# Output product, norm and first query of a second transformer block, one token block at a time

## The diff under test

The first output slot is computed as before. The other three are computed for the first token block, then for the second one, with the second block's slots put between steps of the first block's norm, query and choice. Norm, shift and first query run per block, in two separate PSUM banks. Sums of squares no longer go through GpSimd. The last slot's tiles get homes of their own (`last_hi`, `last_lo`, in the place of part of `small`), and its lower parts go to VectorE. The first gather additionally waits for the second block's spread. The diff's core:

```diff
-    if weight_slot(S_PLE + 2) <= n < weight_slot(S_OUT2 + 2):
+    if weight_slot(S_PLE + 2) <= n < weight_slot(S_OUT2 + 2) or n == weight_slot(S_OUT2 + 3):
...
+        last_tiles = 2 * weight_slot(S_OUT2 + 3)
+
+        def hi_home(tile):
+
+            if tile < last_tiles:
+                return whi[:, tile % TILES, :]
+            return last_hi[:, tile - last_tiles, :]
...
+        norm_banks = (4, 7)
...
-            residual(S_OUT2, 6, 5, opened=first_banks)
+            def out_block(j, b, halves=(0, 1)):
+
+                n = S_OUT2 + j
+                if b == 0:
+                    bank(n)
+                else:
+                    pe.wait_ge(S("first_added"), j)
+                for t in halves:
+                    hi, lo = split_tile(2 * weight_slot(n) + t)
+                    to = pair(n % BANKS)[:, t, of_block(b)]
+                    for k in range(C):
+                        mm(to, hi[:, k, :], nh[:, k, of_block(b)], start=(k == 0), stop=False)
+                        mm(to, lo[:, k, :], nh[:, k, of_block(b)], start=False, stop=False)
+                    for k in range(C):
+                        last = mm(to, hi[:, k, :], nl[:, k, of_block(b)], start=False, stop=(k == C - 1))
+                if 1 in halves:
+                    last.then_inc(S("out_blocks"), 1)
+
+            def block_sums(b, chunks):
+
+                for c in chunks:
+                    pe.wait_ge(S("squared"), 5 * C + 1 + (3 * b + c // 2 if c >= 2 else 0))
+                    last = mm(ps[:, norm_banks[b], 0:P], sq[:, c, of_block(b)], ones[:, :], start=(c == 0),
+                              stop=(c == C - 1))
+                if C - 1 in chunks:
+                    last.then_inc(S("sum_ready"), 1)
+
+            def block_spread(b):
+
+                pe.wait_ge(S("root_inverted"), 6 + b)
+                nc.tensor.transpose(ps[:, norm_banks[b], T:T + P], rinv[:, b:b + 1].to_broadcast([P, P]), ident
+                                    ).then_inc(S("spread"), 1)
+
+            first_banks = (5, S_PQ % BANKS)
+            features(S_OUT2, split_at=6)
+            out_block(1, 0)
+            block_sums(0, (0, 1))
+            out_block(2, 0)
+            block_sums(0, (2, 3))
+            out_block(3, 0)
+            block_sums(0, (4, 5))
+            open_sums(first_banks[0])
+            out_block(1, 1, (0,))
+            block_sums(0, (6, 7))
+            out_block(1, 1, (1,))
+            block_spread(0)
...
-            def first_query():
+            def first_query(b):
 
                 w = query_weights(0)
-                for b in range(TB):
-                    cols = slice(b * P, (b + 1) * P)
-                    for k in range(C):
-                        if b == 0:
-                            pe.wait_ge(S("shifted"), C + k + 1)
-                        for t in range(2):
-                            last = mm(ps[:, first_banks[b], t * P:(t + 1) * P], w[t][:, k, :], sq[:, k, cols],
-                                      start=False, stop=(k == C - 1), skip_group_check=True)
-                        if b == 1 and k == 1:
-                            first_scores(0)
-                    last.then_inc(S("queried"), 1)
+                for k in range(C):
+                    pe.wait_ge(S("shifted"), (1 + b) * C + k + 1)
+                    for t in range(2):
+                        last = mm(ps[:, first_banks[b], t * P:(t + 1) * P], w[t][:, k, :], sq[:, k, of_block(b)],
+                                  start=False, stop=(k == C - 1), skip_group_check=True)
+                last.then_inc(S("queried"), 1)
...
-            first_query()
+            first_query(0)
+            out_block(2, 1)
+            first_scores(0)
+            out_block(3, 1)
+            block_sums(1, range(C))
+            bank(S_PQ)
+            open_sums(first_banks[1])
+            block_spread(1)
+            first_query(1)
...
-            for c in range(C):
-                square(5, c)
-                if c == C - 3:
-                    load_root()
-            root(5)
-            shift(1, 3 * C)
+            highs(2 * weight_slot(S_PQ))
+
+            def square_block(j, b):
+
+                if b == 0:
+                    act.wait_ge(S("first_added"), j)
+                else:
+                    act.wait_ge(S("banks_freed"), S_OUT2 + j + 1)
+                two = slice(2 * j, 2 * j + 2)
+                fn(sq[:, two, of_block(b)], h[:, two, of_block(b)], ACT.Square).then_inc(S("squared"), 1)
+
+            def block_root(b):
+
+                act.wait_ge(S("sum_ready"), 6 + b)
+                fn(std[:, 0, b:b + 1], ps[:, norm_banks[b], 0:1], ACT.Sqrt, bias=eps[:, 0:1], scale=1.0 / D
+                   ).then_inc(S("std_ready"), 1)
+
+            def block_shift(b, first):
+
+                for c in range(C):
+                    act.wait_ge(S("scaled"), (1 + b) * C + c + 1)
+                    fn(sq[:, c, of_block(b)], sq[:, c, of_block(b)], ACT.Identity, bias=mod[:, first + c:first + c + 1]
+                       ).then_inc(S("shifted"), 1)
+
+            act.wait_ge(S("banks_freed"), S_OUT2 + 1)
+            act.wait_ge(S("sum_ready"), 5)
+            fn(sq[:, 0:2, :], h[:, 0:2, :], ACT.Square).then_inc(S("squared"), 1)
+            load_root()
+            for j in range(1, 4):
+                square_block(j, 0)
+            block_root(0)
+            block_shift(0, 3 * C)
...
-            act.wait_ge(S("banks_freed"), S_PQ)
-            first_out(0)
-            first_out(1)
+            first_query_out(0)
+            square_block(1, 1)
+            first_scores_out(0)
+            for j in range(2, 4):
+                square_block(j, 1)
+            block_root(1)
+            block_shift(1, 3 * C)
+            first_query_out(1)
+            first_scores_out(1)
...
-            for j in range(4):
-                product(S_OUT2 + j)
+            modulated_gain(V("norm2", 0, C), 4 * C)
+
+            def out_added(j, at, sem):
+
                 for t in range(2):
                     c = 2 * j + t
-                    ins = v.scalar_tensor_tensor(h[:, c, :], pair((S_OUT2 + j) % BANKS)[:, t, :],
-                                                 mod[:, 2 * C + c:2 * C + c + 1], h[:, c, :], ALU.mult, ALU.add)
-                ins.then_inc(S("banks_freed"), 1)
-            modulated_gain(V("norm2", 0, C), 4 * C)
-            norm(5, coef[:, 0:C], sq, "scaled")
-
-            v.tensor_tensor(gtb, cols(mod[:, 5 * C:6 * C], P),
-                            ones[:, :].unsqueeze(1).to_broadcast([P, C, P]), ALU.mult).then_inc(S("gate_columns"), 1)
+                    ins = v.scalar_tensor_tensor(h[:, c, at], pair((S_OUT2 + j) % BANKS)[:, t, at],
+                                                 mod[:, 2 * C + c:2 * C + c + 1], h[:, c, at], ALU.mult, ALU.add)
+                ins.then_inc(S(sem), 1)
+
+            def block_added(j, b):
+
+                dve.wait_ge(S("out_blocks"), 3 * b + j)
+                out_added(j, of_block(b), ("first_added", "banks_freed")[b])
+
+            def block_inverse(b):
+
+                dve.wait_ge(S("std_ready"), 6 + b)
+                v.reciprocal(rinv[:, b:b + 1], std[:, 0, b:b + 1]).then_inc(S("root_inverted"), 1)
+
+            def block_scaled(b):
+
+                dve.wait_ge(S("spread"), 6 + b)
+                for c in range(C):
+                    v.scalar_tensor_tensor(sq[:, c, of_block(b)], h[:, c, of_block(b)], coef[:, c:c + 1],
+                                           ps[:, norm_banks[b], T:T + P], ALU.mult, ALU.mult).then_inc(S("scaled"), 1)
+
+            product(S_OUT2)
+            out_added(0, slice(0, T), "banks_freed")
+            lows(2 * weight_slot(S_PQ))
+            for j in range(1, 4):
+                block_added(j, 0)
+            block_inverse(0)
+            block_scaled(0)
+            block_added(1, 1)
...
+            block_added(2, 1)
             choose(0, 0)
+            block_added(3, 1)
             choose(0, 1)
+            block_inverse(1)
             choose_first()
+            block_scaled(1)
+            gate_columns()
...
-            for c in range(1, C - 2):
-                add_square(5, c)
 
 
             def fetch(j, k):
 
                 g = j * TK + k
+                if j == 0 and k == 0:
+                    pool.wait_ge(S("spread"), 7)
```

More of the change, by code:

```diff
@@ L167 @@
                           ("w_pool", 4 * T)])
-ADDED = (1, 2, 3, 5)
+ADDED = (1, 2, 3)
 class Chain:
@@ L216, in program @@
         con = sb("con", [P, N_CON])
-        small = sb("small", [P, N_SMALL])
+        with nc.sbuf_tensor("small", [P, N_SMALL], F32) as small:
+            pass
+        small_head = sb("small_head", [P, TILE])
+        last_hi = sb("last_hi", [P, 2, TILE], F32R)
+        last_lo = sb("last_lo", [P, 2, TILE], F32R)
+        small_tail = sb("small_tail", [P, N_SMALL - 5 * TILE])
         keys = sb("keys", [P, 2 * PH, P])
@@ L337, in program, with lo_home, of_block @@
         both_gains = coef[:, 2 * C:4 * C].rearrange("p (c x) -> p c x", x=2)
```

(65 more changed lines are left out.)

## The program it belongs to

```python
x = x + gt1[:, None, :] * jnp.einsum('bsd,de->bse', y, w_out[l])
h2 = modulate(rmsnorm(x, norm2_g[l]), sh2, sc2)
x = x + gt2[:, None, :] * peer_ffn(h2, ...)
...
# peer_ffn
q = jnp.einsum('bsd,dk->bsk', h, w_query).reshape(B, S, PEER_HEADS, 2, PEER_HALF)
sc = jnp.einsum('bshpc,hpnc->bshpn', q, sub_keys)
s1, i1 = lax.top_k(sc[..., 0, :], PEER_TOPK)
s2, i2 = lax.top_k(sc[..., 1, :], PEER_TOPK)
...
top_s, sel = lax.top_k(cand_s, PEER_TOPK)
idx = jnp.take_along_axis(cand_i, sel, axis=-1)
...
u = expert_u[ec]
a = jax.nn.gelu(jnp.einsum('cd,chkd->chk', xc, u), approximate=False) * wc
return jnp.einsum('chk,chkd->cd', a, expert_v[ec])
```

## Baseline

| | before |
|---|---|
| median of three runs | 1471.41 us (1470.6 to 1474.13) |
| profiled execution, its own time | 1471.96 us |
| span of its trace | 1470.2 us |
| TensorE busy | 1332.2 us, 91% |
| VectorE busy | 947.3 us, 64% |
| ScalarE busy | 554.7 us, 38% |
| GpSimd busy | 577.2 us, 39% |
| rows gathered | 268.45 MB, 43.9% of the DMA engines' span |
| mean granted TensorE clock | 0.97 of full speed |

### Its profile

The page is one execution under the profiler, slowest core; times in us unless marked ns, Lnnn a source line. Parts: engine busy times, 40 slices in busy tenths (PEclk is TensorE's granted clock), DMA queues, the critical chain, the costliest instruction groups (busy, mean ns, idle before and its releaser), DMA issues.

```text
span 1470.2 us, 20670 instructions
## 1 busy us (share of the span) xinstructions
PE 1332.2 (91%) x7572; PEld 1014.5 (69%) x7572; DVE 947.3 (64%) x1827; ACT 554.7 (38%) x1003; POOL 577.2 (39%) x399
## 2 busy tenths in 40 slices
PE   9999989998999999999999899987878778878777
PEld 8999989978899999899999665433323333333332
DVE  3787554445677655575663756877777777777755
ACT  4444355425444445655653312322212222222312
POOL 2445556512344555000303444644443444444440
PEclk9999999999999999999999999999899998998999
DMA  6777764211677754255336999999999999999996
GB/s 251 264 278 277 268 222 150 101 58 68 234 260 280 261 183 161 87 203 187 127 115 258 369 420 397 421 422 421 422 422 421 421 422 422 422 422 422 422 422 261
DMA packets 60053, 427.99 MB, mean 291 GB/s; under 512 B 6672, under 2 KB 6992, under 8 KB 8912
## 3 DMA queue, kind: packets, MB, share of 16 engines
q0 software_dynamic: 36864, 268.45, 43.9%
q1 hardware_dynamic: 22320, 156.90, 29.7%
q10 hardware_dynamic: 800, 1.70, 0.3%
HBM read 425.98 MB, written 1.05 MB: 290 GB/s over the span
## 4 chain that ended last, share of the span: by engine, by line
PE 63%; DMA 23%; DVE 7%; issue 3%; ACT 3%; POOL 0%; DVEq 0%; ACTq 0%; POOLq 0%; SPq 0%
DMA rows_w<-in_expert_uv,arena 17%; PE ps L528 11%; PE ps L533 11%; PE ps L529 11%; PE ps L1056 6%; PE ps L1060 6%; DMA rows_x<-in_expert_uv,arena 4%; PE ps L619 2%; PE ps L617 2%; PE ps L618 2%; DMA arena<-in_expert_uv,arena 2%; PE ps L1012 2%; PE ps L558 1%; PE ps L715 1%; DMA ring<-in_w 1%
## 5 line engine op out<-in xcount | busy, mean ns | idle before, releaser
L393 POOL TENSOR_TENSOR wlo<-ring,whi 128x1024 fp32r<-128x1024 f32 x98 | 250.0, 2554 | 359.7 <-ACT whi L1155 359.0
L1155 ACT ACTIVATE whi<-ring 128x1024 fp32r<-128x1024 f32 x220 | 230.6, 1057 | 304.8 <-PE ps L533 160.1
L528 PE MATMUL ps<-nh,whi 128*128 128x256 f32 x1312 | 329.5, 288 | 6.0 <-ACT nh L1173 3.5
L529 PE MATMUL ps<-nh,wlo 128*128 128x256 f32 x1312 | 324.4, 284 | 0.0
L393 DVE TENSOR_TENSOR wlo<-ring,whi 128x1024 fp32r<-128x1024 f32 x122 | 172.4, 1424 | 158.2 <-ACT whi L1155 157.5
L528 PEld LDWEIGHTS ps<-nh,whi 128*128 128x128 f32 x1312 | 252.7, 193 | 10.6 <-issue 4.3
L529 PEld LDWEIGHTS ps<-nh,wlo 128*128 128x128 f32 x1312 | 253.4, 193 | 0.1
L533 PE MATMUL ps<-nl,whi 128*128 128x256 f32 x1312 | 190.8, 286 | 0.1
L533 PEld LDWEIGHTS ps<-nl,whi 128*128 128x128 f32 x1312 | 171.7, 193 | 4.3 <-DVE nl L1591 1.0
L2289 POOL DMA_INDIRECT arena<-in_expert_uv,arena x91 | 101.5, 1115 | 157.1 <-PE ps L1060 116.2
L2070 DVE CUSTOM_DVE_ANT_0 arena<-arena 128x1024 f32<-128x1024 f32 x91 | 110.9, 1223 | 48.8 <-DMA arena<-in_expert_uv,arena 47.8
(11 more groups left out here) (366 smaller groups left out, 2403.0 us busy)
## 6 DMA issues: line engine op xcount, KB each, us to landing
ring<-in_w SPq DMA_DIRECT2D x112, 1024.0 KB, 4.8
arena<-in_wmod SPq DMA_DIRECT2D x24, 1024.0 KB, 4.8
arena<-in_w SPq DMA_DIRECT2D x6, 1024.0 KB, 8.7
small<-in_small SPq DMA_DIRECT2D x2, 938.5 KB, 7.3
arena<-in_expert_uv,arena POOLq DMA_INDIRECT x91, 26.4
rows_w<-in_expert_uv,arena POOLq DMA_INDIRECT x68
h<-in_x SPq DMA_DIRECT2D x2, 512.0 KB, 5.4
keys<-in_keys SPq DMA_DIRECT2D x1, 1024.0 KB, 8.3
```

Source lines behind the costliest of these rows:

```text
L393: return v.tensor_tensor(wlo[:, tile % TILES, :], ring[:, tile // 2 % RAW, at:at + TILE], whi[:, tile % TILES, :].bitcast(F32), ALU.subtract)
L528: mm(to, hi[:, k, :], nh[:, k, :], start=(k == 0), stop=False)
L529: mm(to, lo[:, k, :], nh[:, k, :], start=False, stop=False)
L1155: fn(whi[:, tile % TILES, :], ring[:, slot % RAW, at:at + TILE], ACT.Copy).then_inc(S("high_w"), 1)
```

## Expected

The prediction took TensorE, which frees the buffers for fetched rows, to bound the kernel: the second query moves by about 21 us and little is given back, a sum of about +20 us, hence 1491 us, range 1477 to 1503.

## Measured

Run time went up by 1.7%.

The changed kernel takes 1497.81 us (median of four runs, 1496.21 to 1498.81) against 1471.78 us before (1470.6 to 1474.13). The ratio is 1.0168, with a 95% interval of 1.0155 to 1.018: 26 us slower. The profiled execution took 1496.21 us, its span is 1494.4 us.

The account below looks back on a forecast made before the run.

Parts of the forecast that it names:

- A narrow matmul costs 0.11 us, because the pace hangs on loading weights: Output product on TensorE: 24 narrow matmuls take 2.6 us instead of 2.88; three slots about 16 us per block, before 17.3.
- The second block's query stands behind the whole first choice: On VectorE the second block's scaling comes after the whole first choice, so that block's query ends near 827 us.
- The first indices come near 820 us, the second query moves by about 21 us: First query at 803 us, first indices near 820 (gather before: 810.58); next query, before at 805.12, about 21 us later.
- VectorE already waited 8.02 us for what the second query leads to, so the next unit's choice and the first weighing move with it: After the second query: VectorE's existing 8.02 us wait means the next unit's choices and first weighing shift with that query.
- Rows are fetched as TensorE frees buffers, so a later start there becomes a later end: Between 882 and 919 us, TensorE busy 35.53 of 37 us, DMA share 0.97: little given back, sum about +20 us.
- The alternative, that the start of the gathers alone sets the end: Narrow matmuls at half cost, indices about 6 us earlier, DMA start alone setting the end: 1465 us; chance of faster 0.08.

## Afterwards

### Why the prediction was right

The prediction was 1491 us, slower, with a range of 1477 to 1503; the kernel took 1497.81 us against 1471.78 us. The main cause of the loss is that three slots of the output product run twice, in passes of 128 columns that cost nearly as much as whole ones: put alone into the kernel before, they cost 14.9 us. The second cause is an order on VectorE, where the second block's scaling stands behind the first choice: with it put ahead, the changed kernel took 9.9 us less. The second query (that of head 1, for both token blocks) comes 26.6 us later, 6.8 us with both undone, and behind it stands the work on TensorE that frees buffers for the gathers.

- *A narrow matmul costs 0.11 us, because the pace hangs on loading weights.* The price is right. Eight narrow ones take 0.89 us, eight full ones 0.96 us. With only the narrow passes put into the kernel before, it took 14.9 us longer (1488.07 against 1473.19 us). The terms overlap: with the full-width product put back into the changed kernel it took only 10.0 us less (1487.82 against 1497.81 us). In the trace of that run TensorE waits for the norm's steps, 3.1 us in four places (0.27, 0.55, 0.47 and 1.78 us), where the changed kernel had narrow passes to do. The reason fits but is not shown: every matmul of these programs has a weight load of its own (7572 of each in the kernel before), so no run separates the load from another fixed cost of a matmul. The Trainium skill, on the page "TensorE: Matmul & The Clock Gate", section "LDWEIGHTS (loading the stationary operand)", gives the load as the columns of the weights divided by 1.2, in ns; for 128 columns that makes 107 ns, an estimate from the page's formula. The traces are close to it: 0.111 us per narrow matmul with new weights each time. The same page of the Trainium skill, in its section "Back-to-back issue gap", lists 134 cycles for a matmul of 128 columns and 262 for 256, says that this leaves the weight load out, and names about 81 ns for 128 columns in a real stream. Here 111 ns were measured, and the measurement decides.
- *The second block's query stands behind the whole first choice.* Right. VectorE scaled the second block 7.1 us after its spread was ready, and TensorE stood idle for 8.04 us. With that scaling put ahead of the rest of the choice, the kernel took 9.9 us less (1487.91 us), although the first gather came 2.5 us later still.
- *The first indices come near 820 us, the second query moves by about 21 us.* Direction right, size low: the first gather was issued at 822.71 us instead of 810.58, and the second query moved by 26.62 us. The mis-sized term is the end of the second block's query, put near 827 us and measured at 831.7 us. The first choice came some 2 us later than put. Two errors stand behind that and partly cancel: the first query was put at 803 us and started at 800.64 us, but then VectorE waited 3.29 us in the middle of the choice for the second block's last slot, a wait that the prediction does not name. The query itself took 5.42 us, not the 3.81 us of the first block's, because the granted clock had fallen to 0.50 while TensorE waited. That leaves about 1 us of the miss that the prediction does not break down.
- *VectorE already waited 8.02 us for what the second query leads to, so the next unit's choice and the first weighing move with it.* Right: they moved by 24.63 and 24.64 us. The row in the trace before names nothing that ended this wait; in the changed kernel the same wait is 17.76 us long, and ScalarE's copy of that query's scores ended it.
- *Rows are fetched as TensorE frees buffers, so a later start there becomes a later end.* Right for the change, as a sum nearly one for one: the first weighing moved by 24.64 us and the span by 24.2 us. The alternative, that the start of the gathers alone sets the end, fell: with the full-width product the first gather moved by 1.1 us and the end by 13.4, and with the scaling put ahead the gather came later and the kernel got faster than the change. But the prediction left out that the gather counts as well. In the kernel before, the DMA share was 0.98 over the first 100 us from the first gather on and 1.01 behind them, so its stream hung on the DMA and hardly on free buffers. In the change the first gather came 12.1 us later, and then the eighth one waited 9.72 us for transposes on TensorE behind the second query; the share over the first 100 us fell to 0.89, and from the first gather to the end it took 671.7 us instead of 659.6. That the delay of the second query alone gives the right sum is therefore in part luck: with the narrow passes alone, with the scaling ahead, and with the scaling ahead and the full width together, the eighth gather did not wait, and the end lay 658 to 661 us behind the first gather. This split is read from the traces, not shown by a run.
- With both the full width and the scaling's place restored, the kernel took 1480.25 us, still 7 us more than before, and the cause of this rest stays open. In the trace the second block's last addition then waits for the first half of the choice, and the norm and query run twice in turn (14.53 us from the first query to the second, where 7.66 us sufficed). The first gather comes 3.6 us later there and the end 3.8 us, both counted from the split of the third output slot; the other 3.3 us of that trace lie ahead of it, where executions of the same code differ by as much. No run took this rest apart.

### What to carry to other kernels

Before a product is cut into narrower column blocks, compare the pace of matmuls with very few columns with that of the full ones: where both are nearly equal (0.10 and 0.12 us here), each further pass over the same weights costs nearly a full one (0.93 of it at 128 columns here). Starting the first transfer is not the same as keeping the stream going: with a fixed number of buffers, look for the first transfer that will wait for one, and for the work that frees it, here the second query. Where none waited and the DMA was full here, the end lay 658 to 661 us behind the first gather, so the first indices count; where one waited, moving the freeing work ahead was worth more: a first gather 2.5 us later bought 9.9 us. And in a block-by-block pipeline on engines that work in program order, the second block's short steps belong ahead of the first block's long ones. That made this one lose less; no order that was run here made it gain.

### What the runs showed of the hardware

TensorE's idle time cost more than the wait itself. Windows of the kernel after (columns as above):

```profile
818.40:826.50 8.10, 0.06 (x2) 0.05 (x1) 7.48 (x28) 0.56 (x2) 3.18 (x3) 0.79 0.25 82
826.50:829.00 2.50, 2.50 (x12) 2.50 (x13) 2.34 (x6) 1.88 (x7) 1.89 (x3) 0.50 0.89 295
829.00:831.70 2.70, 2.70 (x22) 2.70 (x22) 0.00 (x0) 0.00 (x0) 2.09 (x3) 0.84 1.02 404
831.70:835.20 3.50, 3.50 (x19) 3.09 (x19) 0.00 (x0) 0.38 (x1) 0.44 (x1) 1.00 1.01 421
```

and of the kernel with the scaling put ahead, where the engine waited only 0.96 us:

```profile
822.00:825.60 3.60, 3.56 (x32) 3.59 (x33) 3.36 (x14) 1.95 (x7) 0.00 (x0) 1.00 0.01 2
```

and of the kernel with the full-width product, the wait and the first two stretches of the query:

```profile
809.20:817.50 8.30, 0.46 (x2) 0.17 (x1) 7.65 (x29) 0.49 (x2) 3.11 (x3) 0.50 0.22 65
817.50:820.50 3.00, 2.95 (x14) 2.98 (x15) 2.42 (x6) 1.96 (x7) 2.39 (x3) 0.50 0.99 347
820.50:823.40 2.90, 2.90 (x20) 2.90 (x20) 0.00 (x0) 0.00 (x0) 2.10 (x3) 0.69 1.00 373
```

After 8.04 us without work the granted clock was 0.50, the 1.2 GHz level, for the first stretch of the query, and only after it 1.00 again, the 2.4 GHz level. The same 32 matmuls took 5.42 us there and 3.81 us without the wait, 1.6 us more. With the full-width product, where the clock was at 0.50 from the start of the wait and longer into the query, they took 6.08 us, 2.3 us more. The kernel before ran three matmuls on constants right behind the norm's spread; the change has none there, and whether such matmuls would have kept the clock up was not run.
